# Eight cores, hybrid decoder layer: finer semaphore waits for TensorE in the inverse of the gated delta-rule heads

## What was changed

Where TensorE waited for a whole level's update (T and TT) before the next mask product, it now waits for T alone, and the wait for TT stands in front of the first product that reads TT. The wait for all three masks is split into one for each.

```diff
-                pe.wait_ge(K["t0ts_done"], 2 * (h + 1))
-                pe.wait_ge(K["lt_done"], 3 * (h + 1))
+                pe.wait_ge(K["lt_done"], 3 * h + 1)
                 for c in range(2):
                     for g in HALF:
                         last = mm(m[2][g, at_half(c)], LT[:, 0, c, g], T[:, 1 + c, :], start=True, stop=True)
                 last.then_inc(K["y_done"], 1)
+                pe.wait_ge(K["t0ts_done"], 2 * (h + 1))
                 pe.wait_ge(K["vb_done"], h + 1)
                 columns(m[3][:, 0:Q], TT[:, 0, :], VB[:, 0, :]).then_inc(K["vn0_done"], 1)
...
-                pe.wait_ge(K["tu_done"], 8 * h + 3)
+                pe.wait_ge(K["lt_done"], 3 * h + 2)
+                pe.wait_ge(K["tu_done"], 8 * h + 1)
                 for c in range(2):
                     for g in HALF:
                         last = mm(m[0][g, at_half(c)], LT[:, 1, c, g], T[:, 1 + c, :], start=True, stop=True)
...
+                pe.wait_ge(K["tu_done"], 8 * h + 3)
                 both(m[2], 2)
                 fill(12)
 
-                pe.wait_ge(K["tu_done"], 8 * h + 6)
+                pe.wait_ge(K["lt_done"], 3 * h + 3)
+                pe.wait_ge(K["tu_done"], 8 * h + 4)
                 for c in range(2):
                     last = mm(m[4][HB:Q, at_half(c)], LT[:, 2, c, HB:Q], T[:, 1 + c, :], start=True, stop=True)
                 last.then_inc(K["y_done"], 1)
                 fill(13)
 
+                pe.wait_ge(K["tu_done"], 8 * h + 6)
                 pe.wait_ge(K["ys_done"], 3 * h + 3)
```

## The computation

```python
lm = jnp.where(strict, jnp.einsum("bhcid,bhcjd->bhcij", kb, k) * decay, 0.0)
tinv = lax.linalg.triangular_solve(lm + eye, eye, left_side=True, lower=True, unit_diagonal=True)
u = tinv @ (v * beta)
w = tinv @ (kb * exp(g_cs))
# scan over chunks
v_new = u_c - w_c @ s
o = qg_c @ s + qk_c @ v_new
s = s * dl_c + kd_c.T @ v_new
```

## Where the time went without the edit

| | value |
|---|---|
| median of 3 runs | 1052.59 us |
| profiled execution | 1052.12 us; span of its slowest core 1049.4 us (cores 1043.5 to 1049.5) |
| busy share of the span | PE 87%, PEld 58%, DVE 45%, ACT 26%, POOL 15% |
| chain that ended last | PE 67%, DMA 26%, DVE 2%, issue 2% |
| 200 to 250 us (heads) | PE 49.77 us of 50, granted clock 1.00, DMA share 0.78, 218 GB/s |
| 500 to 550 us (last head, then the state-space groups) | PE 50.00 us of 50, granted clock 1.00, DMA share 0.81, 240 GB/s |

### Profiler output for the unedited kernel

The page is one execution under the profiler, slowest core; times in us unless marked ns, Lnnn a source line. Parts: engine busy times, 40 slices in busy tenths (PEclk is TensorE's granted clock), DMA queues, the critical chain, the costliest instruction groups (busy, mean ns, idle before and its releaser), DMA issues.

```text
span 1049.4 us, 28356 instructions; the slowest of 8 cores (1043.5 to 1049.5 us)
## 1 busy us (share of the span) xinstructions
PE 911.4 (87%) x12369; PEld 608.6 (58%) x12369; DVE 470.8 (45%) x1209; ACT 271.9 (26%) x651; POOL 160.7 (15%) x244
## 2 busy tenths in 40 slices
PE   3999999999999999999999999998676758666665
PEld 2577777777777777777776676767435433222221
DVE  5755555555555555554433342323203365443342
ACT  3523433343334333343202220303101011000001
POOL 1022221111222221111100000000000044232310
PEclk9999999999999999999999999999857655555555
DMA  8998768776687777766789999998999999999997
GB/s 260 324 249 266 218 221 228 236 226 206 205 211 229 228 228 212 246 212 196 231 246 299 333 309 338 326 332 270 334 325 340 297 292 339 341 340 333 344 341 241
DMA packets 69882, 287.33 MB, mean 274 GB/s; under 512 B 8112, under 2 KB 8304, under 8 KB 61568
## 3 DMA queue, kind: packets, MB, share of 16 engines
q1 hardware_dynamic: 59184, 214.46, 64.0%
q0 software_dynamic: 10400, 70.85, 22.0%
q10 hardware_dynamic: 176, 0.23, 0.1%
HBM read 285.15 MB, written 0.36 MB: 272 GB/s over the span
## 4 chain that ended last, share of the span: by engine, by line
PE 67%; DMA 26%; DVE 2%; issue 2%; SPq 1%; ACT 1%; POOL 0%; POOLq 0%; DVEq 0%; ACTq 0%
PE ps_low L470 21%; PE ps_high L470 20%; DMA ring<-up,arena 15%; PE ps_low L539 11%; DMA ring<-w_stream 11%; PE ps_high L477 4%; PE ps_low L477 2%; PE ps_low L880 1%; SPq L449 1%; PE ps_low L567 1%; PE ps_low L641 1%; DVE arena L1454 1%; PE ps_low L648 1%; PE ps_high L539 1%; PE ps_low L679 1%
## 5 line engine op out<-in xcount | busy, mean ns | idle before, releaser
L470 PE MATMUL ps_high<-arena,ring 128*64 128x272 f32 x1728 | 232.9, 396 | 16.7 <-DMA ring<-w_stream 16.7
L470 PE MATMUL ps_low<-arena,ring 128*64 128x272 f32 x1664 | 210.4, 395 | 0.2 <-DMA ring<-w_stream 0.2
L539 PE MATMUL ps_low<-ring,arena 128*32 128x128 f32 (+1 forms) x3968 | 179.9, 306 | 33.4 <-DMA ring<-w_stream 29.2
L539 PEld LDWEIGHTS ps_low<-ring,arena 128*32 128x32 f32 (+1 forms) x3968 | 125.2, 120 | 73.0 <-DMA ring<-w_stream 41.5
L470 PEld LDWEIGHTS ps_high<-arena,ring 128*64 128x64 f32 x1728 | 126.4, 138 | 60.5 <-issue 20.0
L470 PEld LDWEIGHTS ps_low<-arena,ring 128*64 128x64 f32 x1664 | 118.3, 137 | 53.7 <-issue 3.8
L1750 DVE SCALAR_TENSOR_TENSOR arena<-arena,ps_high 128x2048 f32<-128x2048 f32 x32 | 73.2, 2288 | 102.8 <-PE ps_high L873 102.8
L880 PE MATMUL ps_low<-ring,arena 128*32 128x512 f32 x256 | 61.9, 1057 | 56.8 <-DMA ring<-up,arena 51.6
L1272 DVE SCALAR_TENSOR_TENSOR arena<-arena 128x272 f32<-128x272 f32 (+1 forms) x216 | 91.3, 448 | 4.0
L1838 POOL DMA_INDIRECT arena<-down,arena x32 | 30.1, 940 | 410.7 <-DVE arena L1711 324.4
L873 PEld LDWEIGHTS ps_high<-hf_hl,token_of 64*128 64x128 f32 x128 | 36.9, 318 | 63.8 <-issue 38.3
(11 more groups left out here) (282 smaller groups left out, 1048.5 us busy)
## 6 DMA issues: line engine op xcount, KB each, us to landing
ring<-w_stream SPq DMA_DIRECT2D x398, 512.0 KB, 8.4
arena<-gcs_scratch POOLq DMA_DIRECT2D x15, 192.0 KB, 7.2
arena<-xT SPq DMA_DIRECT2D x4, 544.0 KB, 9.0
arena<-w_stream SPq DMA_DIRECT2D x4, 512.0 KB, 8.5
arena<-const SPq DMA_DIRECT2D x1, 878.5 KB, 13.8
arena<-gcs_scratch POOLq DMA_DIRECT2D x1, 512.0 KB, 13.4
arena<-down,arena POOLq DMA_INDIRECT x32, 33.2
ring<-up,arena POOLq DMA_INDIRECT x32, 34.3
```

The source lines that it names most:

```text
L470: last = mm(out[g, :], lhsT[:, g], rhs, start=start, stop=stop)
L539: last = mm(out[j * width:(j + 1) * width, to:to + cols], tokens, weights_of(half)[:, at:at + cols], start=start, stop=(part == KT - 1 or ...
```

## A guess before measuring

The prediction took TensorE to set the pace in the heads. Gains at the second and third level less added waits, (0.45 + 0.25 - 0.08) x 16 = 9.9 us, gave 1042.7 us, range 1037 to 1049.5.

## Timing with the edit

Run time went down by 0.75%.

The kernel after the change takes 1044.46 us (median of 6 runs) against 1053.1 us for the kernel before on the same chip: ratio 0.9925, 95% interval 0.9913 to 0.9936. That is faster by 0.75%, or 1053.1 x 0.0075 = 7.9 us; the forecast was 1042.7 us. The ratio is that of the fast runs: the longest ones (1071.41 and 1116.08 us before, 1154.98 us after) fell into a slower state of the chip, so the plain medians differ by 8.6 us instead.

What follows compares the result with a forecast made beforehand.

Steps and rivals of the forecast that it cites:

- TensorE paces the heads, and what it gets back reaches the end: Heads: TensorE busy 49.77 of 50 us, DMA share 0.78, so time regained moves everything behind it, weight stream included.
- 0.45 us per head at the second level: Second mask product: starting once T is ready takes away up to 0.57 us per head; 0.45 us taken.
- 0.25 us per head at the third level: Third mask product: weight loads idle 0.47 us, no idle matmul time; a gain of 0.25 us per head taken.
- Nothing to gain at the first level: First level of each head: waits had ended by the time TensorE came, so no gain.
- The moved waits for TT would not bind: Products reading TT: it is read one fill later, its additions long done, so the moved waits should cost no waiting.
- 0.02 us for each added wait, 0.08 us a head: Four more waits per head, mostly hidden under running matmuls: a cost of 0.02 us each, 0.08 us per head.
- The way in which the kernel would have become slower: Heads: only 3.4 us gained while 64 added waits cost 0.20 us each, 12.8 us: 1062 us; chance of slower 0.06.

## Review

### Why the time fell by 0.75%, and where the prediction's terms were off

**The main cause.** Between two levels of the inverse VectorE makes one addition to T (0.29 us) and two to TT (0.60 us). The next mask product reads T alone, but waited for all three, and TensorE runs in program order, so the projection work behind it (the next fill) stood too. With the second level's product alone waiting for T, the fourteen heads from the second to the fifteenth took 419.41 instead of 425.75 us, 6.34 us less, and the kernel's ratio was 0.9938. With the third level's alone they took 2.27 us less (ratio 0.998). Both with nothing else changed gave 8.59 us, close to the sum; the whole change 8.22 us. With every wait in its new place but both products waiting for T and TT, no gain was left (ratio 1.0041).

**TensorE paces the heads, and what it gets back reaches the end: right, but not in sixteen heads.** The DMA engines were at a share of 0.78 between 200 and 250 us before. The last head's output product came 7.93 us earlier, the kernel ended 7.9 us earlier by its ratio. The forecast counted sixteen heads alike; the row of the second product's wait that it read had 15 of them. In the last head 16 and 32 matmuls stand ahead of the two products, longer than the additions take, and it gained nothing. In the first, TensorE stands still for 0.5 to 2.6 us behind the second product, at a product that reads the weight ring, and the head took 30.32 us after against 30.31 before (medians; single cores differ by up to 3.4 us). So fourteen heads carry the gain.

**0.45 us per head at the second level: right in size, without a reason for the number.** The interval to the preceding mask product fell from 2.454 to 2.056 us, 0.40 us; with this level alone changed the stretch behind the product fell by another 0.05 us, and 6.34 / 14 = 0.45 us. The prediction took 0.45 us between 0.23 (idle matmuls) and 0.57 us (a product that starts as soon as T is there), so that the size was met is luck. T isn't what holds the product now. The fill's matmuls ahead of it start in pairs, 0.228 us apart, and the product followed the last pair by 0.628 us before and by 0.228 us after (medians of the starts): the 0.40 us between the two stood in the trace of the kernel before. Letting the first load follow T by 0.053 instead of 0.116 us left the interval at 2.055 us.

**0.25 us per head at the third level: too high.** It came to 2.27 / 14 = 0.16 us. The weight loads stood idle for 0.47 us and the matmuls by their rows not at all; the truth lay between. TensorE's loads run ahead of its matmuls (223.47 and 223.70 us for this product in the changed kernel), so part of a gap in the loads is covered by matmuls that are still streaming: the eight of the fill hold the product 0.92 us behind the fill's start, though T was ready 0.42 us before it. From the last pair of the fill the product came after 0.390 us before and 0.236 us after, with the pairs 0.229 us apart: again the starts had the size. The Trainium skill (Perfetto Trace Analysis, section "Tensor Engine Instruction (MATMUL, LD_WEIGHTS)") says both, that the ends of matmuls are estimated and that loads can be pulled ahead of matmuls in flight; the trace agrees, with 0.47 us of idle loads worth 0.16 us. The Trainium skill's section "Identifying the Most-Contended Engine" on the same page takes the loads' busy share, beside the share of peak FLOPs, for a better measure of how near TensorE is to its limit than the busy share of the matmuls. In the same 50 us of the kernel before and the changed one (window, its length, then busy us of PE and PEld)

```profile
200.00:250.00 50.00, 49.77 (x797) 36.78 (x795) 26.62 (x78) 18.61 (x47) 11.72 (x20) 1.00 0.78 218
200.00:250.00 50.00, 50.00 (x815) 37.58 (x813) 27.45 (x79) 18.83 (x48) 11.92 (x20) 1.00 0.75 219
```

The trace agrees in this: PE had 0.23 us left to rise in, with 815 matmuls in place of 797, and PEld rose by 0.80 us.

**Nothing to gain at the first level: right.** With the wait for TT's first copy moved behind the product, the stretch ahead of the product stayed at 1.317 us (1.318 before); moving it and splitting the mask wait without the finer waits for T gave no gain.

**The moved waits for TT would not bind: right.** No wait for the TT additions is left in the list of the changed kernel's matmul waits.

**0.02 us for each added wait, 0.08 us a head: too high, and wrong in kind.** Leaving the first level and the mask wait as before, two waits fewer, shortened the fourteen heads of the changed kernel by 0.37 us, 0.03 us a head; what the two moved waits for TT cost is within the 0.45 and 0.16 us above. The cost isn't the same for each. A satisfied wait directly ahead of a binding one cost about 0.09 us, seen with the products put back to waiting for T and TT: the stretches to the second and the third product grew from 2.454 to 2.547 and from 3.209 to 3.300 us. The way in which the kernel would have become slower, 0.20 us for each of 64 waits, didn't come.

**The sum.** Forecast (0.45 + 0.25 - 0.08) x 16 = 9.9 us; by the terms as measured (0.45 + 0.16 - 0.03) x 14 = 8.1 us, with 8.22 us in these heads and 7.9 us on the whole kernel. The direction and the place were right. The third level was sized 0.09 us a head too high and the waits 0.05 us too dear, which takes back half of it; most of the difference is the two heads that show no gain.

### What to carry to other kernels

When an engine that sets the pace runs in program order, make each wait ask for just what the next instruction reads, and put the wait for the rest where the rest is first read: two waits changed so were worth 0.8% here. Size such a gain on TensorE by starts: how long after the last matmul ahead of it the product starts, less the usual distance of those matmuls. That gave 0.40 and 0.16 us here (0.628 - 0.228 and 0.390 - 0.229), against a measured 0.45 and 0.16 us; idle time in the matmul row was too low a figure (0.23 and 0) and idle time in the load row too high (0.71 and 0.47). Count only the passes of a loop in which the wait stands in the trace (15 of 16 here), and of these not one that stands still a little later anyway. Don't split a wait that is satisfied long before; in front of a wait that binds, it costs.

### What was not expected of the hardware

A wait more is an instruction more where two waits stand ahead of one TensorE product. In the changed kernel the trace has a semaphore instruction of 0.051 us on the line of the wait for T, 0.076 us ahead of the first load at 220.62 us; with one wait there is none, and the load itself waits. The first load follows the addition that releases it by 0.053 us behind one wait and by 0.116 us behind two, the same in the median whether T or TT is waited for. With the fill holding the product this cost next to nothing; with TT binding, the products came 0.09 us later, more than the 0.063 us of the loads. The other 0.03 us lie between the first load and its matmul: 0.002 us apart behind one wait, 0.030 us behind two. Why the matmul follows later, and whether the order of the two waits matters, wasn't tried.
